# History products of a decoder step taken in pairs of tiles, alternating between PSUM banks

## The chip, the cores and the metric

One Trainium2 chip, 8 NeuronCores, one program on all of them; each core computes 128 of the 1024 prompt positions and one of the 8 sample sequences, and nothing is exchanged between cores. The metric is device time in microseconds (us) of the slowest core; lower is better.

## The reference

One layer of a hybrid decoder trunk in float32. What matters here: the input projection `proj = h @ w_in`, whose columns feed four branches, and two recurrences over the prompt (HGRN2 with `fa`, `ia`; mLSTM with `kb`, `vb`).

```python
proj = h @ w_in
forget = lb + (1.0 - lb) * sigmoid(fa)          # HGRN2 decay, k_a = 1 - forget, v_a = ia
s_new  = exp(g_last) * s + einsum('blhd,blhv->bhdv', k_dec, vc)          # matrix state of HGRN2
c_new  = carry_decay * c + einsum('blh,blhd,blhv->bhdv', w_state, kc, vc) # matrix state of mLSTM
...
merged = sum_n sigmoid(gates_n) * (branch_n @ w_branch_n)
x = x + merged @ w_out
y = rms_norm(x + square(relu(rms_norm(x) @ w_up)) @ w_down)
```

A core that owns positions 128c to 128c+127 needs the states at its first position, so it needs `fa`, `ia`, `kb` and `vb` of all positions before it ("history", up to 896 of them).

## The kernel before, in words

The kernel is written engine by engine. One list, `ITEMS` (built by `plan()`), sets the order of the work, and each engine walks the same list and does its own share of each item, in order; semaphores join the engines. Nothing is reordered later.

**Units and history tiles.** The own 136 positions go through "units" of 256 weight columns (16 float32 products each, line 526). The history goes through products of float32r operands that are split in a high and a low part: for each of 8 slices k of the 1024 inputs three products are summed in one PSUM bank, high by high, high by low and low by high (`product`, lines 532 to 534), so 24 products make one block or tile. In the **fa stage** a block is 128 features by 448 positions (`fa_hist`, 4 blocks b for each of the two halves of the history; half 0 is the near one, half 1 the far one). In the **ia, kb and vb stages** a tile is 128 positions by 512 features (`tile`, t = 0 to 6). All three products of all slices of a tile go to one bank before the next tile begins.

**Banks.** The results of all jobs rotate through four PSUM banks (`bank`, `RING = 4`); TensorE waits before a job until the bank's previous result has been read (`wait_bank`, semaphores `bank_free0` to `bank_free3`).

**What follows a tile.** In the ia stage, after tile t come: `turn_decayed` t (TensorE transposes four 128x128 blocks of `dec` into bank 5, line 654; VectorE copies them to `kd`, line 1485; TensorE may not overwrite bank 5 before that copy, semaphore `kd_copied`), `state` t-1 (four products into bank 4, line 662, from `kd` and from `vt`, the tile that ScalarE has read out of PSUM, line 837), and on VectorE two items of `taps` (16 multiply-adds of a 31-tap convolution, line 1114). After tile 6 comes `state` 6 too. VectorE takes the copy and the taps in the order of the list: copy 0, taps, copy 1, taps, and so on. In the kb stage VectorE reads the tiles out, and after tile 0 it computes a short convolution and the last taps, after tile 1 `ln_sum`; TensorE has one product each for `ln_mean` (after tile 2) and `ln_var` (after tile 4). In the vb stage ScalarE reads tile t into `va`, and `state` t-1 follows tile t.

**Ahead of the ia stage.** VectorE reads fa block (0, half 1) out of PSUM, then starts `rows_calc` 0 (a row of 1032 gate values, tile `hk`), which ScalarE continues (lines 969, 970) after the gates of that block (lines 983, 986); from there a chain of VectorE and ScalarE work runs to the high parts of the ia weights (line 837) and, behind them on ScalarE, the copies of units `bc` 0 and 1 out of their banks (tile `bcs`). Tiles ia 0 and 1 use those two banks.

TensorE's own waits in the history products are on `w_lo_done` (the low part of the weights, asked for at each of the 8 slices of each tile), `hist_lo` and the bank.

Of the kernel before, what the change touches and what calls it, by code (L numbers as in the profile page):

```python
# [24 lines left out]
P = 128  # L25
D = 1024
KT = D // P
# [10 lines left out]
NH = HIST // P  # L38
RW = 36
HF = HIST // 2  # L40
# [165 lines left out]
JOB = {it: n for n, it in enumerate(JOBS)}  # L206
# [3 lines left out]
SIDE = {it: n for n, it in enumerate([it for it in ITEMS if it[0] in SIDE_KINDS])}  # L210
UNIT_AT = {x: n for n, x in enumerate(UNITS)}
RING = 4
TAIL = UNIT_AT["qa", 0]


# [25 lines left out]
def build(nc, a, o):  # L241
    with ExitStack() as top:
# [5 lines left out]
        def sem(name):  # L248
            if name not in sems:
                sems[name] = top.enter_context(nc.semaphore(name))  # L250
            return sems[name]
# [34 lines left out]
        with ExitStack() as st:  # L286
            w_hi = sb(st, "w_hi", [P, KT, 512], F32R)
            w_lo = sb(st, "w_lo", [P, KT, 512], F32R)
            xh_hi = sb(st, "xh_hi", [P, KT, HIST], F32R)
            xh_lo = sb(st, "xh_lo", [P, KT, HIST], F32R)  # L290
# [75 lines left out]
        def bank(j):  # L366
            return ps[:, j % RING, :]

# [131 lines left out]
        def _(pe):  # L500
            def wait_bank(it):
                j = JOB[it]
                if j >= RING:
                    pe.wait_ge(sem(f"bank_free{j % RING}"), j // RING)

# [7 lines left out]
            def done(it, mm):  # L513
                mm.then_inc(sem("job_done"), 1)
# [12 lines left out]
                                       src[:, k, 0:n], start=k == 0, stop=k == nk - 1)  # L527
                return mm

            def product(out, lh, ll, rh, rl, first, last):  # L530

                pe.matmul(out, lh, rh, start=first, stop=False)  # L532
                pe.matmul(out, lh, rl, start=False, stop=False)  # L533
                return pe.matmul(out, ll, rh, start=False, stop=last)  # L534

            def first_unit(it):

                w = raw_k(0)
# [41 lines left out]
            for it in ITEMS:  # L580
# [8 lines left out]
                elif kind == "hist_norm":  # L589
                    pe.wait_ge(sem("hist_added"), KT * (it[1] + 1))  # L590
                    side_done(it, pe.matmul(ps[:, 6, 0:HF], ones[:, :], dec[:, 2, it[1] * HF:(it[1] + 1) * HF],
                                            start=True, stop=True))
                elif kind == "rows_part":

                    _, half, part = it
                    pe.wait_ge(sem("wif_made"), 2)
                    pe.wait_ge(sem(f"xh_in{half}{part}"), 16)
                    c = slice(half * HF, (half + 1) * HF)
                    for j in range(4):
                        k = 4 * part + j  # L600
                        mm = pe.matmul(ps[32 * j:32 * j + 32, 4 + half, 0:HF], wif[:, 1, k, :], xh_raw[:, k, c],  # L601
                                       start=part == 0, stop=part == 1)
                    mm.then_inc(sem("rows_part"), 1)
                elif kind == "rows_part_own":
                    for k in range(KT):
                        j = k % 4
                        mm = pe.matmul(ps[32 * j:32 * j + 32, 7, 0:T], wif[:, 0, k, :], ho[:, k, 0:T], start=k < 4,
                                       stop=k >= 4)
                    mm.then_inc(sem("rows_part_own"), 1)
                elif kind == "rows_hist":  # L610
# [3 lines left out]
                    c = slice(it[1] * HF, (it[1] + 1) * HF)  # L614
# [5 lines left out]
                elif kind == "rows_cols":  # L620
                    pe.wait_ge(sem("rows_act"), 2)
                    pe.wait_ge(sem("con_in"), 16)
                    for t in range(NH):
                        pe.transpose(ps[:, 6, t * H:(t + 1) * H], hc[0:H, t * P:(t + 1) * P], ident[0:H, 0:H])
                        mm = pe.transpose(ps[:, 7, t * H:(t + 1) * H], h_rstd[0:H, t * P:(t + 1) * P], ident[0:H, 0:H])
                    side_done(it, mm)
                elif kind == "fa_hist":
                    _, b, half = it
                    wait_bank(it)
                    wait_hist_lo(pe, half)  # L630
                    for k in range(KT):
                        pe.wait_ge(sem("w_lo_done"), 2 * (k // 2) + 2)
                        c = slice(half * HF, (half + 1) * HF)
                        w = slice(b * P, (b + 1) * P)
                        mm = product(bank(JOB[it])[:, 0:HF], w_hi[:, k, w], w_lo[:, k, w], xh_hi[:, k, c],
                                     xh_lo[:, k, c], k == 0, k == KT - 1)
                    done(it, mm)
                elif kind == "tile":
                    _, name, t = it
                    g = ("fa", "ia", "kb", "vb").index(name)  # L640
                    wait_bank(it)
                    for k in range(KT):
                        pe.wait_ge(sem("w_lo_done"), 8 * g + 2 * (k // 2) + 2)
                        c = slice(t * P, (t + 1) * P)
                        mm = product(bank(JOB[it]), xh_hi[:, k, c], xh_lo[:, k, c], w_hi[:, k, :], w_lo[:, k, :],
                                     k == 0, k == KT - 1)
                    done(it, mm)
                elif kind == "turn_decayed":
                    t = it[1]
                    pe.wait_ge(sem("decayed"), FT)  # L650
# [2 lines left out]
                    for h in range(H):  # L653
                        mm = pe.transpose(ps[:, 5, h * P:(h + 1) * P], dec[:, h, t * P:(t + 1) * P], ident)
                    mm.then_inc(sem("kd_turned"), 1)
                elif kind == "state" and it[1] == "ia":
                    t = it[2]
                    pe.wait_ge(sem("kd_copied"), t + 1)
                    wait_evac(pe, ("tile", "ia", t))
                    for h in range(H):  # L660
                        c = slice(h * P, (h + 1) * P)
                        mm = pe.matmul(ps[:, 4, c], kd[:, t % 2, c], vt[:, t % 2, c], start=t == 0 and h == 0,  # L662
                                       stop=t == NH - 1, skip_group_check=True)
                    mm.then_inc(sem("s_summed"), 1)
                elif kind == "state":
                    t = it[2]
# [6 lines left out]
                    for h in range(H):  # L673
                        mm = pe.matmul(ps[:, 4 + h // 2, h % 2 * (P + 1):(h % 2 + 1) * (P + 1)],  # L674
                                       kw[:, t, h * P:(h + 1) * P], va[:, t % 2, h, 0:P + 1],
                                       start=t == 0 and h % 2 == 0, stop=t == NH - 1, skip_group_check=True)
# [7 lines left out]
                elif kind == "a_level":  # L684
                    pe.wait_ge(sem("a_level"), it[1] + 1)
                    for h in range(H):
                        mm = pe.matmul(heads(6)[:, h, :], kA[:, h, 0:OWN], qA[:, h, 0:OWN], start=True, stop=True)  # L687

                    if 1 << it[1] <= LS:
                        mm = pe.matmul(smp(), kA_s[:, :], qA[:, :, OWN:T], start=True, stop=True)  # L690
                    side_done(it, mm)
                elif kind in ("a_turn_v", "a_turn_k", "b_turn_v", "b_turn_k"):
# [7 lines left out]
                    mm = pe.transpose(smp(P), few[:, :], ident)  # L700
                    side_done(it, mm)
                elif kind == "a_out":
                    pe.wait_ge(sem("states_in"), 32)
                    for h in range(H):
                        out = pair(6 + h // 2)[:, h % 2, :]
                        pe.matmul(out[:, 0:OWN], vO[:, h, :], scT[:, h, 0:P], start=True, stop=False)
                        pe.matmul(out[:, 0:OWN], s_st[:, h, :], qA[:, h, 0:OWN], start=False, stop=True)
                    for h in range(H):
                        pe.matmul(pair(6 + h // 2)[:, h % 2, OWN:T], s_in[:, h, :], qA[:, h, OWN:T],
                                  start=h % 2 == 0, stop=False, skip_group_check=True)  # L710
                    for j in range(2):
                        mm = pe.matmul(smp_pair(6, j), vS[:, :], scS[:, 2 * j * LS:(2 * j + 2) * LS], start=False,
                                       stop=True, skip_group_check=True)
                    side_done(it, mm)
                elif kind == "a_state":
# [3 lines left out]
                    mm = pe.matmul(ps[:, 7, 0:H * P], kS[:, :], vS_h[:, :, :], start=True, stop=True)  # L719
                    side_done(it, mm)  # L720
                elif kind in ("a_norm", "b_norm"):
                    pe.wait_ge(sem(kind[0] + "_sq"), 1)
                    sq = sqA if kind == "a_norm" else sqB
                    for j in range(2):
                        mm = pe.matmul(pair(6 + j), ones[:, :], sq[:, 2 * j:2 * j + 2, :], start=True, stop=True)
                    side_done(it, mm)
                elif kind == "b_cols":
# [4 lines left out]
                    for j in range(2):  # L732
                        mm = pe.matmul(ps[0:HS, 7, j:j + 1], rows_s[:, j, :, :], ones[0:H, 0:1], start=True, stop=True)
                    side_done(it, mm)
                elif kind in ("b_inter", "b_floor", "b_decay"):
                    pe.wait_ge(sem("row_spread"), ("b_decay", "b_inter", "b_floor").index(kind) + 1)
                    for j in range(2):
                        mm = pe.matmul(pair(6 + j), ones[0:H, :], aden[0:H, 2 * j:2 * j + 2, :], start=True, stop=True)
                    side_done(it, mm)
                elif kind == "b_score":  # L740
# [3 lines left out]
                    mm = pe.matmul(smp(), kB_s[:, :], qB[:, :, OWN:T], start=True, stop=True)  # L744
                    side_done(it, mm)
                elif kind == "b_state":
                    for h in range(H):
                        mm = pe.matmul(ps[:, 6 + h // 2, h % 2 * (P + 1):(h % 2 + 1) * (P + 1)], kwO[:, h, :],
                                       vbO[:, h, 0:P + 1], start=True, stop=True)
                    side_done(it, mm)  # L750
                elif kind == "b_state_s":
                    pe.wait_ge(sem("v_spread"), 1)
                    for j in range(2):
                        mm = pe.matmul(pair(6 + j, P + 1), kwS[:, :], vbS_h[:, 2 * j:2 * j + 2, 0:P + 1], start=True,
                                       stop=True)
                    side_done(it, mm)
                elif kind == "b_out":
                    pe.wait_ge(sem("qn"), 1)

                    for j in range(2):  # L760
                        t = slice(2 * j, 2 * j + 2)
                        pe.matmul(pair(4 + j), ones[:, :], qn[:, t, :], start=True, stop=False)
                        pe.matmul(pair(4 + j)[:, :, 0:OWN], ones[:, :], wT[:, t, :], start=False, stop=False)
                    for h in range(H):
                        out = pair(6 + h // 2)[:, h % 2, :]
                        pe.matmul(out[:, 0:OWN], vbO[:, h, 0:P], wT[:, h, :], start=True, stop=False)
                        pe.matmul(out[:, 0:OWN], c_st[:, h, 0:P], qs[:, h, 0:OWN], start=False, stop=True)
                    for h in range(H):
                        pe.matmul(pair(6 + h // 2)[:, h % 2, OWN:T], c_in[:, h, 0:P], qs[:, h, OWN:T],
                                  start=h % 2 == 0, stop=False, skip_group_check=True)  # L770
# [1003 lines left out]
```

## Time and profile before

| | us |
|---|---|
| median of 3 runs | 555.21 |
| lowest and highest of the 3 | 554.67, 652.94 |
| the profiled execution's own time | 555.83 |
| span of its slowest core (core 5), first to last instruction | 554.0 |
| spans of the eight cores | 552.1 to 554.0 |

The profile is of the slowest core. "Busy" of PE (TensorE) counts products whose ends are modelled and that overlap; what matters for a stream of products is the distance from one start to the next. PEld is the loading of the stationary operand, beside PE. DVE is VectorE, ACT ScalarE, SP the queue that issues transfers. Times in rows are us from the span's start. A float32 product is carried out as two recorded products, a float32r product as one.

### The profile page before, as it was taken

How to read it: one execution, taken by the hardware profiler on the slowest of the kernel's cores; microseconds unless marked ns; L12 is line 12 of the kernel's file. 1: busy time of each engine (PE TensorE's matmuls, PEld its weight loads, DVE VectorE, ACT ScalarE, POOL GpSimd, SP SyncE). 2: the span in 40 equal slices, each digit the busy share in tenths (PEclk: the TensorE clock that was granted, in tenths of full speed). 3: DMA queues.
4: the chain of work that ended last, by engine and by line, in shares of the span. 5: the costliest groups of instructions: out<-in, count | busy, mean ns of one | idle time of the engine just before them, and what ended most of it. 6: DMA issues, size and time to landing. Idle time of an engine off the chain costs nothing.

```text
span 554.0 us, 9056 instructions; the slowest of 8 cores (552.1 to 554.0 us)
## 1 busy us (share of the span) xinstructions
PE 540.0 (97%) x3890; PEld 503.6 (91%) x3890; DVE 229.8 (41%) x518; ACT 126.4 (23%) x227; POOL 20.0 (4%) x27
## 2 busy tenths in 40 slices
PE   4999999999999999999999999999999999999995
PEld 4999789988888889888999999999999999999995
DVE  2335956998887627000332412454643310000024
ACT  2237867740031114010211010132001100000001
POOL 0033420000000000000000000000000000000000
PEclk9999999999999999999999999999999999999999
DMA  8999600350002100400799866464799888888911
GB/s 210 332 316 328 237 1 0 106 199 1 1 1 103 50 0 1 153 0 1 240 336 342 334 208 227 151 247 160 247 292 332 270 283 293 283 284 274 253 17 41
DMA packets 19815, 99.10 MB, mean 179 GB/s; under 512 B 1940, under 2 KB 7452, under 8 KB 8896
## 3 DMA queue, kind: packets, MB, share of 16 engines
q1 hardware_dynamic: 19776, 98.53, 53.9%
q8 instruction: 31, 0.51, 0.4%
q14 instruction: 8, 0.07, 0.0%
HBM read 96.22 MB, written 2.30 MB: 178 GB/s over the span
## 4 chain that ended last, share of the span: by engine, by line
PE 84%; DVE 7%; ACT 5%; issue 2%; DMA 2%; SPq 0%; DVEq 0%; ACTq 0%
PE ps L526 38%; PE ps L809 8%; PE ps L532 7%; PE ps L534 7%; PE ps L533 7%; PE ps L787 5%; PE ps L822 3%; DVE w_lo L1111 2%; DMA w_raw<-in_wts 2%; PE ps L687 1%; PE ps L674 1%; PE ps L662 1%; DVE h_rstd L1424 1%; ACT L983 1%; ACT dec L986 1%
## 5 line engine op out<-in xcount | busy, mean ns | idle before, releaser
L526 PE MATMUL ps<-ho,w_raw 128*128 128x136 f32 (+2 forms) x896 | 110.1, 281 | 0.0
L526 PEld LDWEIGHTS ps<-ho,w_raw 128*128 128x128 f32 x896 | 107.2, 189 | 2.6 <-issue 2.2
L532 PE MATMUL ps<-w_hi,xh_hi 128*128 128x512 f32 x168 | 67.0, 399 | 0.0
L534 PE MATMUL ps<-w_hi,xh_lo 128*128 128x512 f32 x168 | 65.5, 390 | 0.0
L533 PE MATMUL ps<-w_lo,xh_hi 128*128 128x512 f32 x168 | 65.4, 389 | 0.0
L526 PE MATMUL ps<-ho,w_more 128*128 128x136 f32 x384 | 47.1, 280 | 0.0
L526 PEld LDWEIGHTS ps<-ho,w_more 128*128 128x128 f32 x384 | 45.3, 189 | 1.3 <-issue 1.1
L1111 DVE TENSOR_TENSOR u_t<-ps,ur 128x272 f32<-128x272 f32 x16 | 7.1, 442 | 88.0 <-ACT ur L900 88.0
L534 PEld LDWEIGHTS ps<-w_hi,xh_lo 128*128 128x128 f32 x168 | 31.5, 188 | 6.7
L533 PEld LDWEIGHTS ps<-w_lo,xh_hi 128*128 128x128 f32 x168 | 31.6, 188 | 6.1
L532 PEld LDWEIGHTS ps<-w_hi,xh_hi 128*128 128x128 f32 x168 | 31.6, 188 | 6.0
L1114 DVE SCALAR_TENSOR_TENSOR y_d<-e_d,par,y_d 128x166 f32<-128x166 f32 x120 | 36.9, 384 | 0.0
L526 PE MATMUL ps<-sq,w_more 128*128 128x136 f32 x256 | 31.0, 279 | 0.0
L526 PEld LDWEIGHTS ps<-sq,w_more 128*128 128x128 f32 x256 | 30.2, 190 | 0.0
L900 ACT ACTIVATE ur<-ps 128x272 f32<-128x272 f32 x16 | 6.4, 397 | 93.1 <-PE ps L526 93.1
L809 PE MATMUL ps<-u_t,w_more 128*128 128x136 f32 x224 | 27.1, 279 | 0.0
L809 PEld LDWEIGHTS ps<-u_t,w_more 128*128 128x128 f32 x224 | 26.5, 190 | 0.0
L532 PE MATMUL ps<-xh_hi,w_hi 128*128 128x448 f32 x64 | 23.7, 370 | 0.0
L533 PE MATMUL ps<-xh_lo,w_hi 128*128 128x448 f32 x64 | 23.4, 365 | 0.0
L534 PE MATMUL ps<-xh_hi,w_lo 128*128 128x448 f32 x64 | 23.4, 365 | 0.0
L1114 DVE SCALAR_TENSOR_TENSOR xh_lo<-xh_raw,par,xh_hi 128x448 fp32r<-128x448 f32 x16 | 17.5, 1146 | 9.7 <-PE ps L601 9.7
L1111 DVE TENSOR_TENSOR w_lo<-w_raw,w_hi 128x512 fp32r<-128x512 f32 x32 | 19.6, 686 | 0.6 <-ACT w_hi L837 0.5
(334 smaller groups left out, 706.1 us busy)
## 6 DMA issues: line engine op xcount, KB each, us to landing
w_raw<-in_wts SPq DMA_DIRECT2D x49, 1024.0 KB, 6.7
w_more<-in_wts SPq DMA_DIRECT2D x36, 1024.0 KB, 6.2
xh_raw<-in_x_hist SPq DMA_DIRECT2D x4, 896.0 KB, 12.4
w_raw<-in_wts SPq DMA_DIRECT2D x4, 256.0 KB, 7.0
xo<-in_x_own SPq DMA_DIRECT2D x2, 334.0 KB, 4.8
x<-in_x_own SPq DMA_DIRECT2D x1, 544.0 KB, 9.2
out_y<-x SPq DMA_DIRECT2D x2, 204.0 KB
out_conf<-e_d SPq DMA_DIRECT2D x1, 392.0 KB
```

The source lines that it names most:

```text
L526: mm = pe.matmul(bank(JOB[it])[:, x * n:(x + 1) * n], w[:, k, x * P:(x + 1) * P], src[:, k, 0:n], start=k == 0, stop=k == nk - 1)
L532: pe.matmul(out, lh, rh, start=first, stop=False)
L533: pe.matmul(out, lh, rl, start=False, stop=False)
L534: return pe.matmul(out, ll, rh, start=False, stop=last)
L662: mm = pe.matmul(ps[:, 4, c], kd[:, t % 2, c], vt[:, t % 2, c], start=t == 0 and h == 0, stop=t == NH - 1, skip_group_check=True)
L674: mm = pe.matmul(ps[:, 4 + h // 2, h % 2 * (P + 1):(h % 2 + 1) * (P + 1)], kw[:, t, h * P:(h + 1) * P], va[:, t % 2, h, 0:P + 1], start=t ...
L787: mm = pe.matmul(bank(JOB[it])[:, x * T:(x + 1) * T], w[:, k, c:c + P], src[:, k, :], start=k == 0, stop=k == FT - 1)
L809: mm = pe.matmul(total(n), w[:, k, n * P:(n + 1) * P], u_t[:, 2 * i + k, :], start=i == 0 and k == 0 and n < 3, stop=False, skip_group_che ...
L822: mm = pe.matmul(total(n), w[:, k, n % 2 * P:(n % 2 + 1) * P], u_t[:, 24 + k, :], start=False, stop=k == KT - 1, skip_group_check=True)
L900: act.activation(ur[:, p % 2, :, :], src, ACT.Relu).then_inc(sem("relu"), 1)
L1111: return dve.tensor_tensor(out, x, y, op)
L1114: return dve.scalar_tensor_tensor(out, x, sc, y, op0, op1)
```

## The change

The far fa blocks 0 and 1, and 2 and 3, and the tiles 0 and 1, 2 and 3, 4 and 5 of ia, kb and vb are computed two at a time: each of the 24 products is issued for the first of the pair and then for the second, into another bank. Tile 6 and the near fa blocks stay alone (there with the same order of products as before). TensorE waits for both banks before a pair, and no longer for `w_lo_done` in tiles after tile 0 and fa blocks after the first. The list of items is as before, so what stood between the two tiles of a pair now stands behind both, and no other engine's order changes.

```diff
+FA_PAIRS = (), (1, 3)
...
                 elif kind == "fa_hist":
                     _, b, half = it
-                    wait_bank(it)
+                    if b in FA_PAIRS[half]:
+                        continue
+                    both = [b, b + 1] if b + 1 in FA_PAIRS[half] else [b]
...
+                    for x in both:
+                        wait_bank(("fa_hist", x, half))
...
                 elif kind == "tile":
                     _, name, t = it
+                    if t % 2:
+                        continue
                     g = ("fa", "ia", "kb", "vb").index(name)
-                    wait_bank(it)
+                    both = [t, t + 1] if t + 1 < NH else [t]
+                    for x in both:
+                        wait_bank(("tile", name, x))
                     for k in range(KT):
-                        pe.wait_ge(sem("w_lo_done"), 8 * g + 2 * (k // 2) + 2)
-                        c = slice(t * P, (t + 1) * P)
-                        mm = product(bank(JOB[it]), xh_hi[:, k, c], xh_lo[:, k, c], w_hi[:, k, :], w_lo[:, k, :],
-                                     k == 0, k == KT - 1)
-                    done(it, mm)
+                        if t == 0 and k % 2 == 0:
+                            pe.wait_ge(sem("w_lo_done"), 8 * g + k + 2)
+                        for n, (lh, rh) in enumerate(((xh_hi, w_hi), (xh_hi, w_lo), (xh_lo, w_hi))):
+                            for x in both:
+                                mm = pe.matmul(bank(JOB["tile", name, x]), lh[:, k, x * P:(x + 1) * P], rh[:, k, :],
+                                               start=k == 0 and n == 0, stop=k == KT - 1 and n == 2)
+                                if k == KT - 1 and n == 2:
+                                    done(("tile", name, x), mm)
```

TensorE before, from the last slice of tile ia 0 to the first products of tile ia 1 (lines 532 to 534 are the products, 654 the transposes of `dec`):

```order
L532 MATMUL ps<-w_hi,xh_hi 128x512 [waits w_lo_done]
L533 MATMUL ps<-w_lo,xh_hi 128x512
L534 MATMUL ps<-w_hi,xh_lo 128x512
L654 MATMUL ps<-con,dec 128x128 [waits decayed]
L654 MATMUL ps<-con,dec 128x128 x3
L532 MATMUL ps<-w_hi,xh_hi 128x512 [waits w_lo_done,bank_free2]
L533 MATMUL ps<-w_lo,xh_hi 128x512
L534 MATMUL ps<-w_hi,xh_lo 128x512
```

TensorE now, from the last slice of tiles ia 0 and 1 to the first products of tiles ia 2 and 3 (line 653 is the products, 663 the transposes, 671 the state products):

```order
L653 MATMUL ps<-w_hi,xh_hi 128x512 x2
L653 MATMUL ps<-w_lo,xh_hi 128x512 x2
L653 MATMUL ps<-w_hi,xh_lo 128x512 x2
L663 MATMUL ps<-con,dec 128x128 [waits decayed]
L663 MATMUL ps<-con,dec 128x128 x3
L663 MATMUL ps<-con,dec 128x128 [waits kd_copied,decayed]
L663 MATMUL ps<-con,dec 128x128 x3
L671 MATMUL ps<-vt,kd 128x128 [waits bank_free1,kd_copied]
L671 MATMUL ps<-vt,kd 128x128 x3
L653 MATMUL ps<-w_hi,xh_hi 128x512 [waits bank_free0,bank_free3]
L653 MATMUL ps<-w_hi,xh_hi 128x512
L653 MATMUL ps<-w_lo,xh_hi 128x512 x2
```

Both `turn_decayed` 0 and 1 now stand behind the pair, one directly behind the other, with the wait for VectorE's copy between them.

TensorE before, in the vb stage, from the last slice of tile vb 1 over `state` 0 (line 674) to tile vb 2:

```order
L532 MATMUL ps<-w_hi,xh_hi 128x512 [waits w_lo_done]
L533 MATMUL ps<-w_lo,xh_hi 128x512
L534 MATMUL ps<-w_hi,xh_lo 128x512
L674 MATMUL ps<-va,dec 128x129 [waits ones_col,s_st,kd_copied,bank_free3,bank_free2]
L674 MATMUL ps<-va,dec 128x129 x3
L532 MATMUL ps<-w_hi,xh_hi 128x512 [waits w_lo_done,bank_free1]
```

TensorE now, in the vb stage, from the last slice of tiles vb 0 and 1 over `state` 0 (line 683) to tiles vb 2 and 3:

```order
L653 MATMUL ps<-w_hi,xh_hi 128x512 x2
L653 MATMUL ps<-w_lo,xh_hi 128x512 x2
L653 MATMUL ps<-w_hi,xh_lo 128x512 x2
L683 MATMUL ps<-va,dec 128x129 [waits ones_col,s_st,kd_copied,bank_free3,bank_free2]
L683 MATMUL ps<-va,dec 128x129 x3
L653 MATMUL ps<-w_hi,xh_hi 128x512 [waits bank_free2,bank_free1]
```

`state` 0 stood a whole tile behind the last product of tile vb 0; now that product is the last but one ahead of it.

## Rows read from the trace of the kernel before

**Rows 1.** The page, its parts 1 (busy), 2 (clock in 40 slices) and 4 (chain).

```profile
PE 540.0 (97%) x3890; PEld 503.6 (91%) x3890; DVE 229.8 (41%) x518; ACT 126.4 (23%) x227; POOL 20.0 (4%) x27
...
PEclk9999999999999999999999999999999999999999
...
PE 84%; DVE 7%; ACT 5%; issue 2%; DMA 2%; SPq 0%; DVEq 0%; ACTq 0%
```

**Rows 2.** Waits of PE over the span: us in total, times, longest.

```profile
PE ps L546 <- DMA w_raw<-in_wts: 7.6, 2, 5.6
...
PE ps L654 <- DVEq L1467: 0.4, 1, 0.4
```

**Rows 3.** Timeline of PE, kb stage: start, us, instruction; tile 1 begins at 177.54.

```profile
177.31 0.39 PE L534 MATMUL ps<-w_hi,xh_lo 128*128 128x512 f32 x1
177.54 0.39 PE L532 MATMUL ps<-w_hi,xh_hi 128*128 128x512 f32 x1
177.77 0.39 PE L533 MATMUL ps<-w_lo,xh_hi 128*128 128x512 f32 x1
...
182.98 0.39 PE L532 MATMUL ps<-w_hi,xh_hi 128*128 128x512 f32 x1
```

**Rows 4.** Timeline of PE, fa stage: far block 1 begins at 85.64, block 2 at 90.51.

```profile
85.64 0.37 PE L532 MATMUL ps<-xh_hi,w_hi 128*128 128x448 f32 x1
...
90.51 0.36 PE L532 MATMUL ps<-xh_hi,w_hi 128*128 128x448 f32 x1
```

**Rows 5.** The page, part 5, a group of float32 unit products (busy, mean ns, idle).

```profile
L526 PE MATMUL ps<-ho,w_raw 128*128 128x136 f32 (+2 forms) x896 | 110.1, 281 | 0.0
```

**Rows 6.** Timeline of PE, ia and vb stages, with the kb units at 164.63.

```profile
116.14 0.48 PE L532 MATMUL ps<-w_hi,xh_hi 128*128 128x512 f32 x1
116.46 0.40 PE L533 MATMUL ps<-w_lo,xh_hi 128*128 128x512 f32 x1
...
122.22 0.66 PE L654 MATMUL ps<-con,dec 128*128 128x128 f32 x4 [0.38 <-DVEq L1467]
...
128.18 0.60 PE L654 MATMUL ps<-con,dec 128*128 128x128 f32 x4
128.61 1.06 PE L662 MATMUL ps<-vt,kd 128*128 128x128 f32 x8
...
162.69 2.10 PE L662 MATMUL ps<-vt,kd 128*128 128x128 f32 x16
164.63 7.58 PE L526 MATMUL ps<-ho,w_raw 128*128 128x136 f32 x64
...
229.12 1.05 PE L674 MATMUL ps<-va,dec 128*128 128x129 f32 x8
```

**Rows 7.** Timeline of DVE: rows chain, ia stage, kb stage.

```profile
87.36 1.21 DVE L1114 SCALAR_TENSOR_TENSOR hk<-r_f 4x1032 f32<-4x1032 f32 x1
90.71 0.62 DVE L1111 TENSOR_TENSOR dec<-ps,h_rstd 128x448 f32<-128x448 f32 x1 [2.15 <-PE ps L534]
...
122.92 0.69 DVE L1485 COPY kd<-ps 128x512 f32<-128x512 f32 x1 [0.25 <-PE ps L654]
...
162.89 0.69 DVE L1485 COPY kd<-ps 128x512 f32<-128x512 f32 x1 [1.30 <-PE ps L654]
...
168.34 0.69 DVE L1496 COPY s_st<-ps 128x512 f32<-128x512 f32 x1
...
177.74 0.69 DVE L1111 TENSOR_TENSOR dec<-ps,wsc 128x512 f32<-128x512 f32 x1 [3.90 <-PE ps L534]
...
187.17 0.33 DVE L1111 TENSOR_TENSOR vt<-vt 128x166 f32<-128x166 f32 x1
```

**Rows 8.** Timeline of ACT: rows chain, reading of banks.

```profile
90.83 1.05 ACT L969 ACTIVATE hk<-hk 4x1032 f32<-4x1032 f32 x1
...
114.36 0.66 ACT L837 ACTIVATE bcs<-ps 128x272 f32<-128x272 f32 x2
...
223.88 0.69 ACT L837 ACTIVATE va<-ps,rcol 128x512 f32<-128x512 f32 x1 [3.67 <-PE ps L534]
```

More of the change, by code:

```diff
@@ L528, in blocks @@
                 return mm
[L530 to L534, printed above, removed]
             def first_unit(it):
@@ L628, in _ @@
                     _, b, half = it
-                    wait_bank(it)
+                    if b in FA_PAIRS[half]:
+                        continue
+                    both = [b, b + 1] if b + 1 in FA_PAIRS[half] else [b]
+                    c = slice(half * HF, (half + 1) * HF)
+                    for x in both:
+                        wait_bank(("fa_hist", x, half))
                     wait_hist_lo(pe, half)
                     for k in range(KT):
[L632 to L636, printed above, removed]
@@ L637, in _ @@
-                    done(it, mm)
+                        if b == 0 and half == 0 and k % 2 == 0:
+                            pe.wait_ge(sem("w_lo_done"), k + 2)
+                        for n, (lh, rh) in enumerate(((w_hi, xh_hi), (w_hi, xh_lo), (w_lo, xh_hi))):
+                            for x in both:
+                                mm = pe.matmul(bank(JOB["fa_hist", x, half])[:, 0:HF], lh[:, k, x * P:(x + 1) * P],
+                                               rh[:, k, c], start=k == 0 and n == 0, stop=k == KT - 1 and n == 2)
+                                if k == KT - 1 and n == 2:
+                                    done(("fa_hist", x, half), mm)
@@ L647, in _ @@
-                    done(it, mm)
+                        if t == 0 and k % 2 == 0:
+                            pe.wait_ge(sem("w_lo_done"), 8 * g + k + 2)
+                        for n, (lh, rh) in enumerate(((xh_hi, w_hi), (xh_hi, w_lo), (xh_lo, w_hi))):
+                            for x in both:
+                                mm = pe.matmul(bank(JOB["tile", name, x]), lh[:, k, x * P:(x + 1) * P], rh[:, k, :],
+                                               start=k == 0 and n == 0, stop=k == KT - 1 and n == 2)
+                                if k == KT - 1 and n == 2:
+                                    done(("tile", name, x), mm)
```

## The prediction, written before the changed kernel ran

> **What bounds the kernel now.** I read the page first: PE is busy 97% of the span, the granted clock is full, which is the level of 2.4 GHz, and the chain that ended last lies on PE for 84% [rows 1]. Then PE's waits: after the weights of the start (7.6 us) there is one wait worth naming, 0.4 us at the first transposes of the ia stage [rows 2]. So nearly every us taken from PE's stream is a us of the kernel, and every us that PE is made to wait is one too. Third, the timeline of PE in the history stages, for the distance between product starts, since the busy figures overlap (0.39 us each, 0.23 apart).
>
> In the kb stage tile 1 starts at 177.54 and tile 2, 24 products later, at 182.98: 5.44 us, 226.7 ns a product of 512 columns [rows 3]. In the fa stage 24 products of 448 columns take 90.51 - 85.64 = 4.87 us, 202.9 ns each [rows 4]. One column in each cycle of 2.4 GHz would be 213.3 and 186.7 ns. What lies on top is 13 and 16 ns. The float32 products have less: 64 records of 136 columns take 7.58 us in all, of which the last shows 0.28 [rows 5, 6], so (7.58 - 0.28) / 63 = 115.9 ns apart; two cycles a column are 113.3, and 2.6 ns are left. These too add one after another into one bank.
>
> Last, the timelines of VectorE and ScalarE, for what stands around the tiles.
>
> **The change: the products.** 4 fa blocks of 24 products and 18 tiles of 24 are paired: 96 + 432 = 528 products. Their number, shapes and weight loads stay; what is new is that neighbours go to different banks. If the excess over the columns fell to the float32 stream's 2.6 ns, a product would take 215.9 and 189.3 ns: 432 x 10.8 = 4.7 us and 96 x 13.6 = 1.3 us, 6.0 us together. That is one end. The nearest row for "next product into another bank" is the border between two tiles where nothing stands between: the last product of kb tile 0 starts at 177.31, the first of tile 1, into the next bank, at 177.54, and the next, into the same bank, at 177.77 [rows 3]. 0.23 us with a change of bank and 0.23 without. The first product of a tile overwrites its bank instead of adding, and it too has 0.23 behind it. So neither the shared bank nor the adding shows as the cause, and I take 0. The other end is the dearest pair of starts of such products, the first after float32 work: 116.14 to 116.46, 0.32 us or 0.09 more than usual [rows 6], 528 x 0.09 = 48 us; nothing says that a change of bank brings that about, and the border row speaks against it.
>
> The Trainium skill (TensorE: Matmul & The Clock Gate, section Back-to-back issue gap) says that in a stream of weight loads and products the spacing is set by both, pipelined. That is a rule against this change, since its weight loads stay as they are; by it the products keep their 227 ns and the sum is the one below. The same section gives N / 2.4 + 2.5 ns for products alone, 215.8 ns here by estimate, which the trace's 227 ns does not reach; by that the sum would be the rival's.
>
> The waits on `w_lo_done` that go cost nothing now: only every third product had one, and 24 products with eight such waits show the same 227 ns as the products beside them [rows 3].
>
> **The change: what is moved.** Five terms, with unchanged spacing.
>
> (a) VectorE can read far fa block 0 only when the pair is nearly over. Block 1 was read at 90.71 [rows 7]; block 0 now ends one product ahead of it, so it is read at 90.5, where before that was done by 87.36. The row `hk` starts at 91.05, ends 1.2 us later, and ScalarE's work on it starts at 92.4, not 90.83 [rows 7, 8]: 1.55 us late. From there the two engines hand work on with no slack to the ia weights and the reading of the bc banks, which ends at 114.36 + 0.66 + 1.55 = 116.57 [rows 8]. The ia pair needs both banks and starts at 116.65, not 116.14: **+0.5**. (The high and low weights, as late, are still ahead of their products.)
>
> (b) Pair ia 0, 1 takes 48 x 0.2267 + 0.1 = 11.0 us and ends at 127.65; `turn_decayed` 0 takes 0.43 (128.18 to 128.61 in tile 1's round [rows 6]) to 128.1. `turn_decayed` 1 stood a tile later; now it stands directly behind and must wait until VectorE has copied bank 5: copy start 0.7 us after the start of the transposes, 0.69 long [rows 6, 7], so 128.3 to 129.0. PE waits **+0.95**. Behind the waiting transposes stand `state` 0 and all further tiles.
>
> (c) VectorE's copies and taps start with copy 0, and that now comes at 128.3, not 122.92 [rows 7]. One copy with 16 taps takes 168.34 - 162.89 = 5.45 us; it used to wait 1.3 us a round for PE [rows 7], so its late start is its loss. Rounds: copy 1 at 133.75; copy 2 needs transposes that stand behind pair 2, 3, 142.05; copy 3 147.5; copy 4, behind pair 4, 5, 155.75; copy 5 161.2; copy 6 166.65, done at 167.35. PE meanwhile: pair 2, 3 from 130.4, pair 4, 5 from 144.1, tile 6 from 157.8, `state` 5 over at 164.7. `state` 6 needs copy 6: **+2.7**, where before it followed at once [rows 6].
>
> (d) The old wait of the first transposes goes, since `decayed` (122.2 + 1.55) is there before 127.65: **-0.4**. Three returns from float32 work to history products fall away in ia and three in vb; at the 0.09 us of the first distance of a run that would be 0.5, but part of it is only how the trace places a first start: **-0.2**.
>
> (e) In the vb stage `state` 0 needs tile vb 0 read out by ScalarE. That read was hidden behind tile 1 (223.88, PE at `state` 0 only at 229.12 [rows 6, 8]); now it begins some 0.43 us after the start of the last product but one (as 177.74 after 177.31 in kb [rows 3, 7]), takes 0.69, and PE is free 0.45 after that start: **+0.7**. Later states find the one before them as cover (two take 164.63 - 162.69 = 1.94 us [rows 6]).
>
> In the kb stage the chain after tile 0 (readout, short convolution, taps, `ln_sum`) takes 187.17 + 0.33 - 177.74 = 9.8 us [rows 7], the pair before `ln_mean` 10.9: hidden, with 1 us to spare. Transfers follow PE's progress and shift with it.
>
> Sum: 0.5 + 0.95 + 2.7 - 0.4 - 0.2 + 0.7 = +4.2 us, all on PE. The profiled execution took 555.83 (span 554.0 and 1.8 around it): 560.0. It stood 0.6 above the median of 555.21, so **559.4** for a median.
>
> **The rivals.**
>
> *The spacing falls to 216 and 189 ns: 554.0.* For it speaks that products at one column a cycle carry an excess that the slower float32 stream lacks. Against it, the border row. The 1.3 us of the fa stage are lost, since (a) is a wait on ScalarE: the pair starts at 116.0. (b) stays; copy 0 is at 127.1, copy 6 done at 165.0, and PE leaves the ia stage 1.3 us later than before, not 3.5. kb gives 144 x 10.8 ns = 1.6 back, vb 1.6 less 0.7. Sum 1.3 - 1.6 - 0.9 = -1.2, from 555.2: 554.0. Even then most of the 6 us would be eaten by the waits. Half the fall lands halfway, at 556.7.
>
> *Each change of bank costs: 570.* If the load of the next weights could not run ahead of a product into another bank, part of the 90 ns of a return would come with each of the 528. At 20 ns that is 10.6 us on top of 559.4, 570.0. From 13 ns a product on it decides that the kernel is slower by over 2% (566.3). Against it again the border row.
>
> *The change doesn't alternate.* The order of the changed kernel shows pairs with two bank waits; I give that nothing.
>
> **How the numbers follow.** Unchanged spacing 0.61, the lower spacing (whole or half) 0.34, dearer products 0.05. The likeliest has its own range of 558 to 561: its waits have bounds of about half a us each in (a), (b) and (e), 1 in (c). The lower spacing spreads over 553 to 557. Together 553.5 to 561.5 holds some 8 in 10. Over 2% is 11.1 us, about what a measurement of this kernel can tell from no change: nothing here gains that (6.0 us is all that the spacing holds), and only the third case, from its middle on, loses it. Faster 0.01, same 0.95, slower 0.04.
>
> **What would show it.** Right: 48 products in 10.9 us in the pairs; a wait of PE of about 0.9 us at the second transposes, about 2.7 at the last state products of ia (for VectorE's copy), 0.7 at the first of vb (for ScalarE), 0.5 at the start of ia; kb units some 3.5 us later than 164.63. Wrong: pairs in 10.4 us; or no wait before the last state of ia.

## The result, and the profile after

The changed kernel takes 561.68 us (median), against 555.21: ratio 1.0112 [1.0093, 1.0132], 6.5 us slower. The forecast was 559.4, its range ended at 561.5: the direction and the four waits that it named were right, the size is short by 2.3 us. Executions in which a whole die ran slower, whatever the kernel, are left out of every ratio.

The profiled execution took 561.49 us, its span is 559.7 on core 6, the slowest. From its page, the parts that [rows 1] show of before:

```profile
PE 541.4 (97%) x3890; PEld 504.1 (90%) x3890; DVE 229.4 (41%) x518; ACT 126.2 (23%) x227; POOL 20.0 (4%) x27
...
PEclk9999999999998999999999999999999999999998
...
PE 94%; DVE 3%; DMA 2%; SPq 0%; issue 0%; ACT 0%; DVEq 0%
```

PE is still 97% busy, with as many instructions. Two digits are new, an 8 of the granted clock in the thirteenth slice (168 to 182 us) and in the last, where PE has no work left. Waits of PE, core 6 (us in total, times, longest), the answer to [rows 2]:

```profile
PE ps L671 <- DVE kd L1494: 2.5, 1, 2.5
...
PE ps L663 <- DVE kd L1494: 0.9, 1, 0.9
PE ps L683 <- issue: 0.6, 1, 0.6
...
PE ps L653 <- ACT bcs L846: 0.4, 1, 0.4
```

The four waits that the prediction named in (c), (b), (e) and (a) are there; the 0.4 us at the first transposes is gone. The same places on PE's timeline, core 6 (start, us, instruction, wait ahead of it), against [rows 6]:

```profile
115.81 0.70 PE L653 MATMUL ps<-w_hi,xh_hi 128*128 128x512 f32 x2 [0.35 <-ACT bcs L846]
...
128.26 0.63 PE L663 MATMUL ps<-con,dec 128*128 128x128 f32 x4 [0.88 <-DVE kd L1494]
...
166.57 1.19 PE L671 MATMUL ps<-vt,kd 128*128 128x128 f32 x8 [2.46 <-DVE kd L1494]
167.57 9.25 PE L527 MATMUL ps<-ho,w_raw 128*128 128x136 f32 x64
176.57 0.72 PE L653 MATMUL ps<-w_hi,xh_hi 128*128 128x512 f32 x2
...
234.48 1.13 PE L683 MATMUL ps<-va,dec 128*128 128x129 f32 x8 [0.60 <-issue]
```

One row stands out: the 64 records of the kb units take 9.25 us, where before they took 7.58 [rows 6]. Nothing about these units was changed. The windows around them, core 6, then core 3 (stretch, length, busy PE, PEld, DVE, ACT, POOL with instructions, granted clock, DMA share, GB/s):

```profile
167.00:168.00 1.00, 1.00 (x9) 1.00 (x8) 1.00 (x5) 0.67 (x2) 0.00 (x0) 0.79 0.08 16
168.00:169.00 1.00, 1.00 (x6) 1.00 (x6) 1.00 (x5) 0.00 (x0) 0.00 (x0) 0.50 0.00 0
169.00:170.00 1.00, 1.00 (x6) 1.00 (x6) 1.00 (x4) 0.00 (x0) 0.00 (x0) 0.50 0.00 0
170.00:171.00 1.00, 1.00 (x7) 1.00 (x6) 1.00 (x5) 0.00 (x0) 0.00 (x0) 0.51 0.00 0
171.00:172.00 1.00, 1.00 (x10) 1.00 (x10) 1.00 (x4) 0.00 (x0) 0.00 (x0) 1.00 0.00 0
```

```profile
167.00:168.00 1.00, 1.00 (x11) 1.00 (x10) 1.00 (x4) 0.13 (x1) 0.00 (x0) 1.00 0.08 16
```

On core 6 PE ran at 0.50, the level of 1.2 GHz, from about 167.6 to 171.0, and began 6 products in a us where core 3, at 1.00, began 11. Ahead of that it had stood idle for 2.46 us at the last `state` of ia. All eight cores had that wait (2.44 to 2.46 us). On six of them the low clock followed, beginning between 0.3 us ahead of the wait's end and, on core 6, 1 us behind it; cores 3 and 5 kept full speed, and they have the shortest spans, 557.2 and 557.3 us against 557.9 to 559.7.

The products themselves, PE of core 6 in the far fa stage and in the kb stage, against [rows 4] and [rows 3]:

```profile
84.72 0.57 PE L636 MATMUL ps<-xh_hi,w_hi 128*128 128x448 f32 x2
...
94.45 0.56 PE L636 MATMUL ps<-xh_hi,w_hi 128*128 128x448 f32 x2
...
182.14 0.62 PE L653 MATMUL ps<-w_hi,xh_hi 128*128 128x512 f32 x2
...
187.58 0.62 PE L653 MATMUL ps<-w_hi,xh_hi 128*128 128x512 f32 x2
```

A row "x2" is one product for each tile of the pair. From 84.72 to 94.45 there are 48 products (9.73 / 48 = 202.7 ns), from 182.14 to 187.58 there are 24 (5.44 / 24 = 226.7 ns). Alternating banks changed nothing.

VectorE's copies 0, 2, 4, 5 and 6 of ia, then ScalarE's work on the rows and its read of tile vb 0, all core 6, against [rows 7] and [rows 8]:

```profile
127.42 0.69 DVE L1494 COPY kd<-ps 128x512 f32<-128x512 f32 x1 [4.07 <-PE ps L663]
...
141.18 0.69 DVE L1494 COPY kd<-ps 128x512 f32<-128x512 f32 x1 [2.90 <-PE ps L663]
...
154.94 0.69 DVE L1494 COPY kd<-ps 128x512 f32<-128x512 f32 x1 [2.79 <-PE ps L663]
...
160.38 0.69 DVE L1494 COPY kd<-ps 128x512 f32<-128x512 f32 x1
...
165.82 0.69 DVE L1494 COPY kd<-ps 128x512 f32<-128x512 f32 x1
```

```profile
91.53 1.05 ACT L978 ACTIVATE hk<-hk 4x1032 f32<-4x1032 f32 x1
...
233.69 1.27 ACT L846 ACTIVATE va<-ps,rcol 128x512 f32<-128x512 f32 x2 [8.88 <-PE ps L653]
```

ScalarE's work on the row `hk` starts 36.84 us after the gate products at 54.69, on core 5 of before 35.23 us after those at 55.60 (90.83 [rows 8]): 1.6 us late, where the prediction has 1.55. VectorE waits 4.07 us for the first transposes and 2.90 and 2.79 for those behind the next two pairs, and each round of copy and taps is 5.44 us whenever it starts (160.38 to 165.82). Copy 6 ends at 166.51, and PE's last `state` starts at 166.57. In the vb stage the profile shows no releaser for PE's wait ("issue"), but ScalarE's read of tile vb 0 (half of the 1.27 us that began at 233.69) ends about where PE goes on.

### The profile page after: what moved, and what is told of

It reads as the page before. It is cut to its first block, busy times and chain, and to the rows that moved or that the text cites. A ratio compares the mean times of both kernels' runs of the same rounds, so it can differ in the third digit from the quotient of the medians.

```text
span 559.7 us, 9042 instructions; the slowest of 8 cores (557.2 to 559.7 us)
## 1 busy us (share of the span) xinstructions
PE 541.4 (97%) x3890; PEld 504.1 (90%) x3890; DVE 229.4 (41%) x518; ACT 126.2 (23%) x227; POOL 20.0 (4%) x27
## 4 chain that ended last, share of the span: by engine, by line
PE 94%; DVE 3%; DMA 2%; SPq 0%; issue 0%; ACT 0%; DVEq 0%
PE ps L527 42%; PE ps L653 20%; PE ps L818 8%; PE ps L636 7%; PE ps L796 5%; PE ps L831 3%; DMA w_raw<-in_wts 2%; DVE y_d L1123 2%; PE ps L696 1%; PE ps L683 1%; PE ps L671 1%; PE ps L596 1%; PE ps L747 1%; DVE kd L1494 0%; PE ps L663 0%
## 5 line engine op out<-in xcount | busy, mean ns | idle before, releaser
L527 PE MATMUL ps<-ho,w_raw 128*128 128x136 f32 (+2 forms) x896 | 111.7, 284 | 0.0
L527 PEld LDWEIGHTS ps<-ho,w_raw 128*128 128x128 f32 x896 | 108.9, 191 | 2.6 <-issue 2.2
L653 PE MATMUL ps<-w_hi,xh_hi 128*128 128x512 f32 x168 | 54.8, 396 | 0.4 <-ACT bcs L846 0.4
L653 PE MATMUL ps<-w_lo,xh_hi 128*128 128x512 f32 x168 | 53.8, 390 | 0.0
L653 PE MATMUL ps<-w_hi,xh_lo 128*128 128x512 f32 x168 | 53.8, 390 | 0.0
L636 PE MATMUL ps<-xh_hi,w_hi 128*128 128x448 f32 x64 | 21.1, 370 | 0.0
L636 PE MATMUL ps<-xh_lo,w_hi 128*128 128x448 f32 x64 | 20.8, 365 | 0.0
L636 PE MATMUL ps<-xh_hi,w_lo 128*128 128x448 f32 x64 | 20.8, 365 | 0.0
```

The costliest lines, as they stand in the source:

```text
L527: mm = pe.matmul(bank(JOB[it])[:, x * n:(x + 1) * n], w[:, k, x * P:(x + 1) * P], src[:, k, 0:n], start=k == 0, stop=k == nk - 1)
L636: mm = pe.matmul(bank(JOB["fa_hist", x, half])[:, 0:HF], lh[:, k, x * P:(x + 1) * P], rh[:, k, c], start=k == 0 and n == 0, stop=k == KT - ...
L653: mm = pe.matmul(bank(JOB["tile", name, x]), lh[:, k, x * P:(x + 1) * P], rh[:, k, :], start=k == 0 and n == 0, stop=k == KT - 1 and n == 2)
```

## Where the time went, stage by stage

Starts on PE, core 6 of each trace, as distances in us: from the last but one of the gate products of the fa stage (8 records of `wif`) to the first ia product, from there to the kb units, from the first of these 64 records to the first kb product, and from there to the qa units behind vb. Cores begin at slightly different times, and distances leave that out. The last two columns are the sum against before, and the measured median or ratio as a difference.

| | to ia | ia | kb units | kb and vb | sum | timed |
|---|---|---|---|---|---|---|
| before | 60.53 | 48.43 | 7.33 | 90.92 | | |
| after | 61.12 | 51.76 | 9.00 | 91.77 | +6.4 | +6.5, timed again +5.8 |
| kb_only | 60.52 | 48.50 | 7.33 | 90.88 | 0.0 | +0.2 |
| ia_alone | 60.80 | 49.79 | 7.33 | 91.74 | +2.5 | +2.4 |
| taps_early | 61.13 | 49.33 | 7.33 | 91.77 | +2.4 | +2.4 |
| fa_alone_again | 60.52 | 51.94 | 8.81 | 91.78 | +5.8 | +5.5 |
| filler_again | 61.13 | 51.76 | 7.33 | 91.75 | +4.8 | +4.4 |
| mended_again | 60.52 | 49.38 | 7.33 | 91.15 | +1.2 | +1.2 |

So the four stages carry the loss of every kernel, to 0.6 us at the most.

## The experiments

**kb_only: only the kb tiles in pairs.** The kb stage had no new wait in the forecast, so this is the alternation by itself.

```diff
-FA_PAIRS = (), (1, 3)
+FA_PAIRS = (), ()
...
-                    if t % 2:
+                    if name in ('kb',) and t % 2:
...
-                    both = [t, t + 1] if t + 1 < NH else [t]
+                    both = [t, t + 1] if name in ('kb',) and t + 1 < NH else [t]
```

> Only the kb tiles are paired; ia, vb and the far fa blocks are one at a time. The kb stage has no item between its tiles that would wait, so this shows the alternating of banks by itself, 144 products of 528. Theory (spacing does not depend on the bank): 226.7 ns a product as before, 555.2 us, ratio 1.000 within 0.001. Rival 1 (alternating saves 10.8 ns a product, hidden by waits elsewhere): 553.6 us, ratio 0.997. Rival 2 (alternating costs): above 556.

1.0003 [0.9989, 1.0018]. PE in a kb pair, core 5:

```profile
176.23 0.62 PE L653 MATMUL ps<-w_hi,xh_hi 128*128 128x512 f32 x2
...
181.67 0.62 PE L653 MATMUL ps<-w_hi,xh_hi 128*128 128x512 f32 x2
```

24 products in 5.44 us, as before. Alternating banks neither gains nor costs anything here; the rivals of 216 ns and of dearer products both fall.

**fa_alone: the far fa blocks singly, all tiles in pairs.** This takes term (a) away and leaves the rest.

```diff
-FA_PAIRS = (), (1, 3)
+FA_PAIRS = (), ()
```

> The changed kernel with the far fa blocks one at a time again; all tiles stay paired. Theory: block 0 of the far half is read out at once, the row chain is not late, TensorE does not wait for the bc banks before the ia pair; 0.5 us less than the changed kernel, 561.2 us, and the other waits and the lower clock as there. Rival (the far pairs save product time): 1 us more than the changed kernel, 562.7.

Its first timing gave one time to go by, 560.97 us, which decides nothing; it was timed again, beside the changed kernel itself.

> The changed kernel itself, on the same chip as the three below, so that they can be set against it. 1.011 to 1.012 of the time before; the clock down at the kb units in most cores.

> The kernel of fa_alone once more, whose first timing gave one undisturbed run (560.97 us). Theory: 0.5 us under the changed kernel beside it. Rival (the far pairs save product time): 1 us above it.

1.0104 [1.0086, 1.0123] for the changed kernel, 1.0099 [1.0080, 1.0117] for this one: the intervals overlap, and the timing alone doesn't tell 0.5 from none. The trace does: the way to ia is 60.52, as before, and PE's wait for `bcs` is gone. Term (a) is 0.6 us.

**ia_alone: the ia tiles singly, kb, vb and far fa in pairs.** This takes (b) and (c) away.

```diff
-                    if t % 2:
+                    if name in ('kb', 'vb') and t % 2:
...
-                    both = [t, t + 1] if t + 1 < NH else [t]
+                    both = [t, t + 1] if name in ('kb', 'vb') and t + 1 < NH else [t]
```

> The changed kernel with the ia tiles one at a time again; kb, vb and far fa stay paired. Theory: the wait for VectorE's copies (0.9 and 2.5 us) goes and with it the fall of the clock at the kb units. But the rows chain is still 1.55 us late through the far fa pair, and now nothing covers it at the first transposes: a wait of 1.9 us there instead of 0.4, and 0.7 us at the first state of vb. 2.3 us above before, 557.5; up to 559.2 if the 1.9 us wait brings the clock down as the 2.5 us one did. Rival (the pairs of ia cost something besides these waits): no better than that, and products of 227 ns gone up somewhere.

1.0044 [1.0022, 1.0065]. PE, core 4 (the other cores show 1.7 us there as well):

```profile
124.24 0.66 PE L663 MATMUL ps<-con,dec 128*128 128x128 f32 x4 [1.66 <-DVEq L1476]
```

The waits for `kd` are gone, and the kb units are back at 7.58 us. But the old wait ahead of the first transposes, 0.38 us before, is 1.66 now: the rows chain is late by the far fa pair, and with single tiles the transposes come early enough to feel it. In the changed kernel the pair of ia tiles hides that. Behind these 1.66 us of idle PE the clock did not fall, in any of the eight cores.

**taps_early: 8 of VectorE's taps moved ahead of the first copy.** If copy 6 is late because VectorE waits for the first transposes, work given to that gap must make copy 6 earlier.

```diff
+        if name == "ia":
+            items.append(taps.pop(0))
...
-            for _ in range(2):
+            for _ in range(1 if name == "ia" and t == 5 else 2):
```

> The changed kernel with one of the 14 groups of 8 taps moved on VectorE from behind the copy of tile ia 5 to ahead of the first copy, where VectorE idles for 4 us; nothing else moves. Theory: the wait before the last state of ia shrinks from 2.5 to 0.2 us, and the granted clock, which fell to 0.5 for 3.4 us right behind that wait in six of eight cores, stays at 1.0, worth another 1.7 us: 557.7 us. Rival (the clock falls for another reason): 559.4 us with the clock still down at the kb units.

1.0043 [1.0025, 1.0060]; by the table 4.0 us better than the changed kernel (6.4 - 2.4). VectorE, core 6, ahead of the last `state`:

```profile
160.57 2.50 DVE L1125 SCALAR_TENSOR_TENSOR y_d<-e_d,par,y_d 128x166 f32<-128x166 f32 x8
162.99 0.68 DVE L1496 COPY kd<-ps 128x512 f32<-128x512 f32 x1
```

Copy 6 comes at 162.99, not 165.82. The 2.46 us wait is gone, and with it the low clock, in all eight cores: one move of eight taps removes both, which speaks for the wait as its cause. It does not yet part the wait from what else the move changed.

**filler: the wait stays, but PE does something in it.** Ten products into an unused bank, ahead of the wait of the last `state`; their result is read by nobody.

```diff
+                    if t == NH - 1:
+                        pe.wait_ge(sem("side_free"), SIDE["rows_cols",] + 1)
+                        for j in range(10):
+                            pe.matmul(ps[:, 7, :], xh_hi[:, j % KT, 512:640], xh_hi[:, j % KT, 0:512], start=True,
+                                      stop=True)
```

> The changed kernel with ten more products of 512 columns on TensorE (2.3 us, results into a free bank, read by nobody) just ahead of its 2.5 us wait before the last state of ia; the wait for VectorE's copy ends when it did. Theory: it is the idle TensorE that brought the granted clock down behind that wait; with the filler the clock stays at 1.0 at the kb units and 1.7 us go, although TensorE does more: 560.0 us. Rival (the clock falls there for another reason, or the wait itself is what costs): 561.7 us or more, clock still 0.5 for some us at the kb units.

Its first timing (560.2 us at best) had no time of the kernel before to set it against, so it was repeated.

> The kernel of filler once more, beside the changed kernel on one chip. Theory: 1.2 to 1.7 us under the changed kernel, although TensorE issues ten products more, with the clock at 1.0 at the kb units in all cores. Rival: no less than the changed kernel.

1.0080 [1.0066, 1.0093], beside 1.0104 [1.0086, 1.0123] for the changed kernel: some 1.3 us faster with ten products more. The intervals overlap a little, so the traces have to bear this out. PE of core 6, and the window behind the wait:

```profile
163.43 2.54 PE L670 MATMUL ps<-xh_hi 128*128 128x512 f32 x10
166.12 1.16 PE L676 MATMUL ps<-vt,kd 128*128 128x128 f32 x8 [0.15 <-DVE kd L1499]
167.11 7.58 PE L527 MATMUL ps<-ho,w_raw 128*128 128x136 f32 x64
```

```profile
168.00:169.00 1.00, 1.00 (x11) 1.00 (x10) 1.00 (x4) 0.00 (x0) 0.00 (x0) 1.00 0.00 0
```

`state` 6 starts no earlier after the ia stage began than in the changed kernel (51.76 in the table), only PE isn't idle ahead of it. The clock stays at 1.00, the units take 7.58 us. None of the 16 cores in the traces of its two timings has the fall at the kb units, against 12 of 16 in the first trace of the changed kernel and that of fa_alone_again, where PE idles in the wait. So it is PE's idleness that brought the clock down, not the lateness. What spares the other four cores, which idled as long, no run here shows.

**mended: all waits but one taken away.** The tiles stay in pairs; the far fa blocks are single, the taps early, and `state` 0 of vb stands behind tiles 2 and 3.

```diff
+        if name == "ia":
+            items.append(taps.pop(0))
...
-            if name != "kb" and t:
+            if name == "vb" and t == 2:
+                items.append(("state", name, 0))
+            if name != "kb" and t and (name, t) != ("vb", 1):
...
-            for _ in range(2):
+            for _ in range(1 if name == "ia" and t == 5 else 2):
...
-FA_PAIRS = (), (1, 3)
+FA_PAIRS = (), ()
```

> All tiles paired, far fa blocks one at a time, one group of taps ahead of the first copy, and state 0 of vb put behind tiles 2 and 3. Theory: of the five waits only the 0.95 us at the second transposes of ia stays, and some 0.2 before its last state; the 0.4 us at the first transposes and 0.2 us of returns are saved: 555.8 us, ratio 1.000 to 1.002. That the pairs with their waits mended stand where the single tiles stood would say that all of the change's cost was its waits and none of it its products. Rival (something else in the pairs costs): 557 or more.

Its first timing gave no time to go by; it was repeated.

> The kernel of mended once more, whose first timing gave no undisturbed run. Theory: 1.000 to 1.002 of the time before, since the wait of 0.95 us at the second transposes stays and 0.6 us go. Rival (something besides the waits costs): 1.003 or more.

1.0021 [1.0011, 1.0030]. Of PE's waits behind the start, core 6, these are left:

```profile
PE ps L667 <- DVE kd L1498: 0.9, 1, 0.9
PE ps L811 <- ACT sq L1068: 0.5, 1, 0.5
```

The second was there before (0.5). The first is term (b); the ia stage as a whole is longer by 0.95. The other 0.2 us are in vb, where no wait is left. With the pairs kept and all waits but one gone the loss is gone but for 1.2 us, and no gain comes to light: pairs in themselves are worth nothing here. No version beat the kernel before.

**probe_add_n and probe_load: what the 13 ns on top of the columns hang on.** Both are made from the kernel before and leave out a part of its results. In the first, each kb product overwrites its bank instead of adding, and the vb products take 256 columns only; in the second the kb products use 64 and the vb products 32 of 128 stationary columns.

```diff
+                        if name == "kb":
+                            for lh, rh in ((xh_hi, w_hi), (xh_hi, w_lo), (xh_lo, w_hi)):
+                                mm = pe.matmul(bank(JOB[it]), lh[:, k, c], rh[:, k, :], start=True, stop=True)
+                            continue
+                        n = 256 if name == "vb" else 512
...
```

```diff
+                        m = {"kb": 64, "vb": 32}.get(name, 128)
+                        c = slice(t * P, t * P + m)
...
```

> The kernel before, leaving out the sums of the kb stage (each of the 24 products overwrites its bank) and half of the columns of the vb stage (256 of 512 in each product). It asks what the 13 ns above 512 columns are. If adding to what a bank holds costs them: kb products 216 ns instead of 227, vb 109 + 13. If they come with each product whatever it does (a change of weights): kb 227, vb 107 + 13 to 16 = 120 to 123 ns. If the weight load shares a read path with the columns, (columns + 128) at 2.82 per ns as 640 in 227 and 576 in 203: kb 227, vb 136 ns.

> The kernel before, leaving out rows of the kb and vb results: their products load 64 (kb) and 32 (vb) stationary columns instead of 128, with 512 moving columns as before. If the weight load takes the 13 ns from the columns in proportion to its size: kb 220, vb 217 ns. If a change of weights costs the same whatever its size, or the bank is the cause: 227 in both.

PE of probe_add_n, core 6, kb and vb, then of probe_load, core 1, kb and vb (granted clock 1.00 in all four stretches):

```profile
172.93 0.39 PE L647 MATMUL ps<-w_hi,xh_lo 128*128 128x512 f32 x1
...
178.37 0.39 PE L647 MATMUL ps<-w_hi,xh_lo 128*128 128x512 f32 x1
...
228.39 0.28 PE L533 MATMUL ps<-w_lo,xh_hi 128*128 128x256 f32 x1
...
231.02 0.28 PE L534 MATMUL ps<-w_hi,xh_lo 128*128 128x256 f32 x1
```

```profile
172.18 0.40 PE L532 MATMUL ps<-w_hi,xh_hi 128*64 128x512 f32 x1
...
177.71 0.39 PE L532 MATMUL ps<-w_hi,xh_hi 128*64 128x512 f32 x1
...
218.82 0.39 PE L532 MATMUL ps<-w_hi,xh_hi 128*32 128x512 f32 x1
...
224.38 0.39 PE L532 MATMUL ps<-w_hi,xh_hi 128*32 128x512 f32 x1
```

Overwriting: 5.44 / 24 = 226.7 ns, no change. 256 columns: 2.63 / 22 = 119.5 ns; one column a cycle is 106.7, so 12.9 are left, nearly as with 512. Stationary operands of 64 and 32 columns: 5.53 / 24 = 230.4 and 5.56 / 24 = 231.7 ns, if anything dearer. So the excess is 13 ns a product with 512 columns and with 256, and neither the bank nor the adding nor a large stationary operand is its cause. It is not the same everywhere: the smaller stationary operands have 17 and 18 ns, and the 448 columns of the fa stage, where history is the moving operand, have 16 (202.7 - 186.7). What it is stays open.

## Why the prediction was nearly right, and where it failed

**The products.** Right: 226.7 and 202.7 ns, as forecast from the border row, and kb_only shows it by itself. By the Trainium skill (TensorE: Matmul & The Clock Gate, section Back-to-back issue gap) the spacing in a stream of weight loads and products is set by both, pipelined. The prediction read that as a rule against a gain, and none came; but probe_load's smaller loads did not shorten the spacing (230.4 and 231.7 ns against 226.7), so in this kernel the size of the load is not what sets it.

**(a) +0.5 at the start of ia.** Measured +0.59 from before's 60.53, and fa_alone takes it back to 60.52.

**(b), (c), (d): +0.95, +2.7, -0.4, and half of the -0.2: 3.15 in the ia stage.** Measured 51.76 - 48.43 = 3.33, with waits of 0.88 and 2.46. taps_early shows the cause of (c), and in mended the wait of (b) is the only one left. The returns that were to give 0.2 are there (the 48 products of a pair take 11.01 us, 129.53 to 140.54 on core 6, where two single tiles took 2 x 5.57), but something that the prediction put at nothing eats them: the rounds of transposes and `state` of two tiles now stand one behind the other. PE, first the start that followed the round at 128.18 [rows 6] on core 5 of before, then a double round on core 6 of the changed kernel:

```profile
129.43 0.48 PE L532 MATMUL ps<-w_hi,xh_hi 128*128 128x512 f32 x1
```

```profile
140.54 0.60 PE L663 MATMUL ps<-con,dec 128*128 128x128 f32 x4
140.98 1.06 PE L671 MATMUL ps<-vt,kd 128*128 128x128 f32 x8
142.02 0.63 PE L663 MATMUL ps<-con,dec 128*128 128x128 f32 x4
...
143.29 0.47 PE L653 MATMUL ps<-w_hi,xh_hi 128*128 128x512 f32 x1
```

A single round took 129.43 - 128.18 = 1.25 us, the double one takes 143.29 - 140.54 = 2.75, a quarter of a us more than two: behind a `state` history products started after 0.82 us, the next transposes start after 1.04.

**(e) +0.7 in vb.** A wait of 0.60, and 0.85 longer from kb to the qa units; in mended, with the `state` moved and no wait left, 0.23. With the other half of the returns the forecast was 0.6.

**The step that failed** is the sum, which took a us of wait as a us of time. It left out what the wait of (c) brings about: the granted clock halves, and the kb units take 1.67 us longer (9.00 - 7.33). That is the bulk of the 2.3 us by which the forecast was short; (a) to (e) add 0.5 (0.59 + 3.33 + 0.85 = 4.77 against 4.25). filler shows that it is the idle PE. Not every core is hit, but the metric is that of the slowest: in the profiled execution the six cores with the fall have a mean clock of 0.993 or 0.994, the two without 0.997, and in all five executions behind the two ratios of this kernel the slowest core had 0.993 to 0.995, which fits a fall in each.

The trace of before held a warning, at its start, where the prediction took the page's row of nines for a full clock throughout. Core 5, the page's; PE's timeline and then two windows:

```profile
5.60 4.39 PE L546 MATMUL ps<-xg,w_raw 128*128 128x166 f32 x16 [5.60 <-DMA w_raw<-in_wts]
11.99 4.01 PE L546 MATMUL ps<-xg,w_raw 128*128 128x166 f32 x16 [2.01 <-DMA w_raw<-in_wts]
```

```profile
12.00:14.00 2.00, 2.00 (x10) 2.00 (x11) 0.00 (x0) 0.00 (x0) 0.00 (x0) 0.71 0.99 323
14.00:16.00 2.00, 2.00 (x9) 2.00 (x8) 0.00 (x0) 0.00 (x0) 0.00 (x0) 0.50 0.97 347
```

Behind a wait of 2.01 us, with 5.60 us of idleness not long before, PE ran at 0.50. The forty slices of the page show nines there; the windows show the fall. They are short of 0.29 x 2 + 0.50 x 2 = 1.6 us of the full clock. It was this core alone: the other seven waited 1.39 us at most for their second weights and kept 1.00. Read ahead of the prediction, this could have put a fall of the clock behind the 2.7 us of (c) beside the sum, as a rival at some 561.

The Trainium skill (TensorE: Matmul & The Clock Gate, section HAM oscillation — how this bites in real kernels) warns that a wait in which PE is idle can bring the clock down to half, so that the block behind it starts slow. The trace agrees: 0.50 with 2.44 to 2.46 us of waiting in six of eight cores.

**The rivals.** Lower spacing: refuted by kb_only and by the pairs of the changed kernel. Dearer products: likewise. In the range the likeliest case had 558 to 561; the measured 561.68 is above that and 0.2 above the whole range's end.

## What to carry to other kernels

When TensorE's stream is bound by the distance between products, look at the border rows first: if a change of bank has the same distance as none, alternating banks has nothing to gain, and what remains of it is the order of work that it shifts. Taking two steps as one delays the first result by a step, and an engine that starts on that result can be late to the end of the stage: behind the first ia product VectorE's first copy came 4.8 us later than before (127.42 - 115.81 against 122.92 - 116.14), its last one still 3.3 (165.82 - 115.81 against 162.89 - 116.14). A wait of TensorE like the 2.46 us here is to be costed with the low clock that may follow it, and with the slowest core in mind; useful work moved into the gap of the engine that is late removed both.

## What the runs showed of the hardware

- The granted clock fell to 0.50 for about 3.4 us (core 6: 0.42 + 1 + 1 + 0.98) with an idle TensorE of 2.44 to 2.46 us, in six of eight cores of the profiled execution, and not in the two others that had the same wait; it did not fall behind 1.66 us (ia_alone) or 0.88 us. Ten products in the gap kept it at 1.00 in all cores.
- At the start of the kernel one core in each of four traces (before, ia_alone, filler, mended) waited 1.86 to 2.01 us for its second weights and ran at 0.50 behind that; every core of the fourteen traces that waited 1.79 us or less there kept 1.00.
- The float32r products of this kernel take 13 ns more than one column a cycle with 512 and 256 columns (226.7 and 119.5 ns) and 16 ns more with 448 (202.7 ns); one bank or two, adding or overwriting made no difference, and stationary operands of 64 and 32 columns gave 230.4 and 231.7 ns.
